# First loads of a hybrid attention layer: SyncE holds its second load until the first has landed, and one key row moves to ScalarE's queue

**Profile.** One profiled execution on the slowest core, in us unless ns is written; L12 is line 12 of the kernel. 1 busy time (PEld: TensorE's weight loads), 2 busy tenths in 40 slices (PEclk: granted clock), 3 DMA queues, 4 the chain that ended last, 5 costly groups with the idle time before them and its releaser, 6 DMA issues.

```text
span 127.6 us, 2183 instructions; the slowest of 8 cores (125.2 to 127.6 us)
## 1 busy us (share of the span) xinstructions
PE 120.2 (94%) x721; PEld 84.4 (66%) x721; DVE 74.0 (58%) x159; ACT 74.3 (58%) x148; POOL 69.0 (54%) x77
## 2 busy tenths in 40 slices
PE   5959999999999999999999999999999999999990
PEld 2417887478846877785895999983564366575650
DVE  1202881170200776877899979992899985735310
ACT  4255931755027994347279776992589279764300
POOL 4047898599770376934959995095444089310000
PEclk9999999999999999999999999999999999999999
DMA  2999999999999950630399843699999957450002
GB/s 75 156 276 309 303 313 296 293 325 309 287 329 332 335 189 0 195 139 3 130 236 298 329 166 110 172 274 308 317 279 326 315 208 180 157 164 3 5 0 82
DMA packets 11262, 27.18 MB, mean 213 GB/s; under 512 B 1393, under 2 KB 3825, under 8 KB 11121
## 3 DMA queue, kind: packets, MB, share of 16 engines
q1 hardware_dynamic: 10802, 26.69, 68.2%
q10 hardware_dynamic: 448, 0.34, 1.3%
HBM read 26.76 MB, written 0.26 MB: 212 GB/s over the span
## 4 chain that ended last, share of the span: by engine, by line
PE 77%; DMA 12%; DVE 3%; issue 2%; ACT 2%; POOL 1%; SPq 1%; ACTq 0%; DVEq 0%; POOLq 0%
PE bank L1134 17%; PE bank L1143 12%; PE bank L1146 12%; DMA w_raw<-in_w 12%; PE bank L1144 11%; PE bank L1110 8%; PE bank L1358 3%; PE bank L1323 2%; PE bank L1330 2%; PE bank L1153 2%; PE bank L1155 2%; PE bank L1157 1%; POOL w_lo L601 1%; DVE neg_max L1072 1%; DVE row_max L1070 1%
## 5 line engine op out<-in xcount | busy, mean ns | idle before, releaser
L601 POOL TENSOR_TENSOR w_lo<-w_raw,w_hi 128x608 fp32r<-128x608 f32 (+2 forms) x23 | 29.6, 1297 | 26.3 <-ACT w_hi L671 26.2
L1143 PE MATMUL bank<-w_hi,hT_hi 128*128 128x480 f32 (+1 forms) x64 | 24.4, 381 | 0.8 <-ACT w_hi L671 0.8
L1146 PE MATMUL bank<-w_lo,hT_hi 128*128 128x480 f32 (+1 forms) x64 | 23.1, 361 | 0.9 <-POOL w_lo L601 0.9
L1144 PE MATMUL bank<-w_hi,hT_lo 128*128 128x480 f32 (+1 forms) x64 | 22.9, 358 | 0.0
L671 ACT ACTIVATE w_hi<-w_raw 128x608 fp32r<-128x608 f32 (+2 forms) x24 | 14.7, 626 | 12.2 <-PE bank L1134 8.6
L874 DVE SCALAR_TENSOR_TENSOR hT_lo<-xT_raw,gain,hT_hi 128x512 fp32r<-128x512 f32 x8 | 9.4, 1183 | 16.1 <-ACT hT_hi L671 16.0
L1143 PEld LDWEIGHTS bank<-w_hi,hT_hi 128*128 128x128 f32 x64 | 12.0, 188 | 4.3 <-issue 3.3
L1146 PEld LDWEIGHTS bank<-w_lo,hT_hi 128*128 128x128 f32 x64 | 12.0, 188 | 2.4 <-POOL w_lo L601 1.5
L1144 PEld LDWEIGHTS bank<-w_hi,hT_lo 128*128 128x128 f32 x64 | 12.1, 188 | 1.2 <-issue 0.2
L1134 PE MATMUL bank<-w_raw,own_raw 128*64 128x392 f32 (+1 forms) x64 | 11.3, 475 | 0.3 <-DMA w_raw<-in_w 0.3
L1005 DVE MAX8 top<-score 128x8 f32<-128x512 f32 x16 | 11.0, 690 | 0.3
(11 more groups left out here) (207 smaller groups left out, 239.2 us busy)
## 6 DMA issues: line engine op xcount, KB each, us to landing
w_raw<-in_w SPq DMA_DIRECT2D x16, 512.0 KB, 8.5
w_raw<-in_w SPq DMA_DIRECT2D x8, 388.0 KB, 10.3
xT_raw<-in_xT SPq DMA_DIRECT2D x8, 256.0 KB, 7.2
w_raw<-in_w SPq DMA_DIRECT2D x8, 256.0 KB, 7.1
w_raw<-in_w SPq DMA_DIRECT2D x7, 192.0 KB, 8.1
memT_raw<-in_memT SPq DMA_DIRECT2D x1, 1024.0 KB, 5.8
home_uq<-in_w SPq DMA_DIRECT2D x2, 512.0 KB, 5.3
home_kidx<-in_w SPq DMA_DIRECT2D x2, 512.0 KB, 8.3
```

Source lines behind the costliest of these rows:

```text
L601: nc.gpsimd.tensor_tensor(lo_of(c), raw_of(c), hi_of(c).bitcast(F32), ALU.subtract).then_inc(lo_pool_ready, 1)
L1143: nc.tensor.matmul(bank, t_hi[:, k, tile(t)], hi[:, cols], start=(k == 0), stop=False)
L1144: nc.tensor.matmul(bank, t_lo[:, k, tile(t)], hi[:, cols], start=False, stop=False)
L1146: return closes(key, nc.tensor.matmul(bank, t_hi[:, k, tile(t)], lo[:, cols], start=False, stop=(k == KC - 1)))
```

**Old kernel.**

| what | us |
|---|---|
| median of three runs | 128.78 |
| lowest and highest of them | 128.69, 144.23 |
| time of the profiled execution | 129.36 |
| its span, slowest core (core 7) | 127.6 |
| shortest span of a core | 125.2 |
| TensorE busy | 120.2 (94%) |

**Reference program.**

```python
h = rms_norm(x, g_in[l])                    # x: 512 x 1024
u = h @ w_in[l]
(q_a, k_a, v_a, q_idx, k_idx, w_idx, z_a,
 c_q, c_kv, k_rope, z_b, q_m, z_m) = jnp.split(u, offsets, axis=-1)
y_a = dsa_attention(q_a, k_a, v_a, q_idx, k_idx, w_idx, g_qa[l], g_ka[l], pos, topk)
y_b = mla_attention(c_q, c_kv, k_rope, w_uq[l], g_cq[l], w_ukv[l], g_ckv[l],
                    g_qb[l], g_kb[l], pos)
y_m = memory_attention(q_m, mem, g_mem[l], w_mk[l], w_mv[l], g_qm[l], g_km[l])
...
x = x + y @ w_out[l]
```

**Patch.**

`row.0` moves from SyncE's list to the head of ScalarE's, so ScalarE's queue carries the gains, `row.0` and `ka.0`. SyncE issues `x.0` and then waits until it has landed before it issues `row.1`. The loads of chunks 1 to 3 follow chunk by chunk (row, ka, x), where they were mixed. The last of the four products with zeros has 256 columns where it had 512.

```diff
-WARM_UP = (512, 512, 512, 512)
+WARM_UP = (512, 512, 512, 256)
...
     LOADS: """
-        x.0 row.0 row.1 x.1 row.2 ka.1 ka.2 ka.3 x.2 x.3 x.4 x.5 row.3 keys_own.0 own.0 keys_own.1 row.4 keys_own.2 ka.4
+        x.0 row.1 ka.1 x.1 row.2 ka.2 x.2 row.3 ka.3 x.3 x.4 x.5 keys_own.0 own.0 keys_own.1 row.4 keys_own.2 ka.4
...
     SCALAR: """
-        ka.0 tables.0 x.0 weights.8 sq.0 x.1 weights.9 weights.10 x.2 sq.1 x.3 sq.2 weights.11 x.4 sq.3 sq.4 weights.12
+        row.0 ka.0 tables.0 x.0 weights.8 sq.0 x.1 weights.9 weights.10 x.2 sq.1 x.3 sq.2 weights.11 x.4 sq.3 sq.4 weights.12
...
                 if kind == "row":
+                    if index == 1:
+
+                        sp.wait_ge(xT_in[0], 16)
                     load_row(sp, index)
```

**Estimate beforehand.** The prediction took the kernel to be bound by the first chunk at its start. An earlier first w_lo (2.2 us) less the wait's cost (0.6) gave 1.6 us less: 127.2 us, between 126.0 and 128.7.

**Outcome.** Run time went up by 0.99%.

| | before | after |
|---|---|---|
| time, us | 129.0 | 130.36 |
| ratio to before, 95% interval | 1 | 1.0099 (1.0072 to 1.0127) |
| span of the slowest core | 127.6 | 128.5 |
| mean span of the eight cores | 126.35 | 127.11 |

The change makes the kernel 1.0% slower. (In two of the runs further down cores 0 to 3 had a granted clock of only 0.92 to 0.96 with every kernel, the one before too; for those two the median spans of cores 4 to 7 are compared.)

The account below looks back on a forecast made before the run.

Parts of the forecast that it names:

- The kernel is bound by the first chunk; TensorE works steadily only from 9.81 us.: At the start: the first chunk's weights, issued at 1.18 us, land 6.23 us later, so TensorE works steadily from 9.81.
- The first w_lo is ready at about 7.6 us, 2.2 earlier.: First chunk: row.0 and ka.0 land at about 5.0 to 5.5 us, so w_lo is ready 2.2 us earlier.
- The wait lets SyncE go on at 4.4 us, and that takes back 0.6 us.: Chunk 1: row.1 is issued only at about 4.4 us, the chunk lands at 8.8 to 9.8, giving back some 0.6.
- What its start gains reaches the end almost undiminished.: From 10 us on: TensorE is busy for the whole of each stretch, so the start's gain should reach the end.
- The way named for the other side: Start: first chunk no earlier, stream 2 us behind, TensorE waits at chunks 1 to 3, clock lost; 130.5 us.
- The zeros.: Ahead of the first products: the shorter product of zeros makes room for the earlier w_lo; eight records took 6.02 us.

**Why the prediction was wrong.**

The forecast was 127.2 us, faster by 1.6; measured were 130.36 us, a ratio of 1.0099 to the kernel before. **The main cause is the wait that holds SyncE's second load until x.0, the first load of the input, has landed.** Added alone to the kernel before, it cost 1.11% (0.46 to 1.76), as much as the whole change. It leaves the transfer engines short of work: from 4 to 6 us they were busy for 0.59 of the time in the mean of the cores, where it had been 0.90, and in the first 10 us a core moved 1.48 MB where it had moved 1.78 (0.46 and 1.56 MB with the wait alone). At the 300 GB/s of the stretches behind, 0.3 MB are about 1 us, by estimate. The second chunk of weights and input was rounded from 10.4 us instead of 9.6 on the median core, and TensorE, bound by its own work from then on, never made up the idle time.

- *The kernel is bound by the first chunk; TensorE works steadily only from 9.81 us.* This step failed. It took the slowest core for all of them. On the median core the first chunk was rounded from 5.5 us, not 7.4, the first product with the rest w_lo started at 8.1 us, not 9.8, and six of eight cores went from the products with zeros into real products without a wait. There the run of zeros set the start, and an earlier first chunk could gain only what the zeros gave up.
- *The first w_lo is ready at about 7.6 us, 2.2 earlier.* This term was too large on the core that it was read from and had the wrong sign on the median core. On core 7 the first product with w_lo started at 8.91 us after 9.81, 0.9 earlier; on the median core at 8.64 us, where it had been 8.07. The sum expected row.0 and ka.0, the first chunk's weights, at 5.0 to 5.5 us; they were rounded from 6.2 us on the median core. Behind row.0 on ScalarE's queue, ka.0 left at 1.65 instead of 1.18 us, and with row.0 back on SyncE's queue ahead of the wait the first chunk was rounded from 4.9 us: it is the move of row.0 that held the chunk up. Even so that kernel did not come below the one before: its ratio was 1.017 (1.0104 to 1.0237), part of it from a fall of the clock far behind the start.
- *The wait lets SyncE go on at 4.4 us, and that takes back 0.6 us.* The mechanism was right and its size wrong. The wait ended earlier than assumed, at 3.4 to 4.2 us, and chunk 1 came later all the same: x.1, now third of its chunk, left at 4.3 to 5.8 us instead of 2.1 and landed at 10.7 on the core that ended last, where the whole chunk had been expected at 8.8 to 9.8. The sum took 251 to 311 GB/s for it, the rates of core 7 behind 8 us; the cores averaged 94 from 4 to 6 us and 194 from 6 to 8. Its own bounds (w_lo at 11.3 to 12.2 us against a TensorE free at 10.9) gave 0.4 to 1.3 us, and 0.6 was taken. TensorE's waits from the end of the zeros to 30 us grew from 0.66 to 1.50 us in the mean of the cores.
- *What its start gains reaches the end almost undiminished.* This held, for a loss. The mean core was 0.83 us late at its first product with own rows and 0.76 at the end of its span.
- *The way named for the other side* was a stream 2 us late, waits at chunks 1 to 3 and a lower clock, with 130.5 us. In part that is what happened: the waits for chunk 1 came, but the cores were about 1 us late and not 2, and the granted clock stayed at 0.995 or more on each core. That 130.5 lies so near the 130.36 measured is partly luck. It was taken for unlikely because of the first step.
- *The zeros.* With the last product of zeros back at 512 columns, where the change had cut it to 256, the changed kernel still took 1.0121 (1.0062 to 1.0181) of the time before: no part of the loss that can be seen.

Taking the wait out of the changed kernel does not repair it but makes it 3.6% slower than before, since row.0 and ka.0 then share the engines packet by packet with SyncE's loads and are rounded only at 7.5 to 8.5 us; moving row.0 to ScalarE's queue alone cost about 2.2% on the cores compared. So the wait and the move belong together: the move alone is worse, and the wait that mends it costs 1% when it stands alone. How much the new order adds is not settled: alone it cost about 0.4% by the spans, without an interval.

**What to carry to other kernels.**

A profile of the slowest core shows the worst case of the start; before a start is called bound by a load, look at the same landmark on every core. A wait that keeps later loads out of the way of the first one costs time where the next load is already near its limit: here three of eight cores waited for the second chunk before the change, all eight did with the wait alone, and holding it back left the transfer engines short of work (busy for 0.46 of the time from 4 to 6 us, before 0.90). A load on a second queue that issues behind a full first one is not ahead of it: with 112 KB more on ScalarE's queue, the first chunk was rounded at 8.0 us on the median core instead of 5.5.

**What the runs showed of the hardware that was not expected.**

- Transfers at the start are slow in a fixed place: from 4 to 6 us the cores averaged 130 GB/s in the kernel before and 94 after, between 256 and 246 GB/s in the two stretches around it before. The dip is there with and without the wait (142 GB/s with the wait taken out). Without the wait the engines were busy all the same (share 0.86 to 0.95), so each packet took longer; with it they also stood idle (share 0.46 to 0.59). What makes the packets slow there was not tried.
- With row.0 on ScalarE's queue and no wait, the idle time behind the zeros cost four of eight cores the full clock for 3.4 to 6.8 us, at gaps of 1.4 to 2.5 us, while four others with gaps of 2.1 to 2.6 us kept it at that point. With row.0 moved alone, two of eight cores lost it, at gaps of 1.1 and 2.5 us.
- The time from a load's issue to its landing is no property of its size alone: ka.0, 192 KB issued at 1.18 us, had landed by 4.8 us on core 3 of the kernel before and only at 7.4 on core 7, in one execution.
